# The rows that a one-hot gather reads: two 32-bit parts in place of three 16-bit parts

## What was changed

`z_parts` becomes two fp32r parts (a rounded copy made on ScalarE and the remainder made on VectorE) in place of three bf16 parts, and `pick2` becomes fp32r. A gather has 32 products in place of 48. The four copies of the second part on ScalarE and the four subtractions of the third part on VectorE are gone. Where `pick2` is a weight operand, the upper 16 bits of each element are read as bf16, with a stride of two. On ScalarE a small Exp is issued ahead of the wait for the group logits, and the high part of one weight half (`dense_hi(DENSE + 2)`) moves ahead of that wait too. Some tiles get other addresses.

```diff
         inA = at("inA", A0, [2, KT, T], r32)
-        z_parts = at("z_parts", A0 + 16 * KB, [3, TT, D], bf16)
+        z_parts = at("z_parts", A0 + 16 * KB, [2, TT, D], r32)
         inB = at("inB", A0 + 16 * KB, [2, KT, T], r32)
...
-        pick2 = at("pick2", S0, [2, TT, 3 * SLOTS], bf16)
-        ident_bf = at("ident_bf", S0 + 2 * KB, [P], bf16)
-        fold2 = at("fold2", S0 + 2 * KB + 256, [2, SLOTS])
-        put_parts = at("put_parts", S0 + 2 * KB + 768, [2, PUT_AT + T], r32)
+        pick2 = at("pick2", S0, [2, TT, 3 * SLOTS], r32)
+        ident_bf = at("ident_bf", S0 + 3 * KB, [P], bf16)
+        fold2 = at("fold2", S0 + 3 * KB + 256, [2, SLOTS])
+        put_parts = at("put_parts", S0 + 3 * KB + 768, [2, PUT_AT + T], r32)
...
-            def z_first(g, t):
+            def z_high(g, t):
 
                 act.wait_ge(z_made, 2 * g + t + 1)
                 nc.scalar.activation(z_parts[:, 0, t, g * 512:(g + 1) * 512], z_sb[:, t, g * 512:(g + 1) * 512],
-                                     ACT.Copy).then_inc(z_part0, 1)
-
-            def z_second(g, t):
-
-                act.wait_ge(z_rest, 2 * g + t + 1)
-                nc.scalar.activation(z_parts[:, 1, t, g * 512:(g + 1) * 512], z_sb[:, t, g * 512:(g + 1) * 512],
-                                     ACT.Copy).then_inc(z_part1, 1)
...
-                     F["w_o"] + 1: [lambda: z_first(0, 0), lambda: z_first(0, 1), lambda: x2_square(0, 0), lambda: x2_square(0, 1)],
-                     F["w_o"] + 2: [lambda: z_second(0, 0), lambda: z_second(0, 1), lambda: x2_turned(0), lambda: x2_turned(1)]}
+                     F["w_o"] + 1: [lambda: z_high(0, 0), lambda: z_high(0, 1), lambda: x2_square(0, 0), lambda: x2_square(0, 1)],
+                     F["w_o"] + 2: [lambda: x2_turned(0), lambda: x2_turned(1)]}
...
             x2_square(1, 0)
-            z_first(1, 0)
+            z_high(1, 0)
             x2_square(1, 1)
             x2_turned(2)
             x2_turned(3)
             act.wait_ge(meansq, 4)
             nc.scalar.activation(stat[:, 6:8], stat[:, 4:6], ACT.Sqrt).then_inc(root, 1)
-            z_first(1, 1)
-            z_second(1, 0)
-            z_second(1, 1)
+            z_high(1, 1)
+            act.wait_ge(warm_used, 2)
+            nc.scalar.activation(stat[:, 23:24], stat[:, 23:24], ACT.Exp).then_inc(warm_used, 1)
+            dense_hi(DENSE + 2)
             act.wait_ge(route_for_exp, 1)
             nc.scalar.activation(R["g_exp"], R["g_exp"], ACT.Exp).then_inc(route_exp, 1)
-            dense_hi(DENSE + 2)
             nc.scalar.activation(ident_bf[:, :], ident, ACT.Copy).then_inc(ident_made, 1)
             nc.scalar.activation(minus_ident[:, :], ident, ACT.Copy, scale=-1.0).then_inc(ident_made, 1)
             act.wait_ge(route_for_exp, 2)
             nc.scalar.activation(to_exp, to_exp, ACT.Exp).then_inc(route_exp, 1)
-            act.wait_ge(warm_used, 2)
+            act.wait_ge(warm_used, 3)
             nc.scalar.activation(stat[:, 23:24], stat[:, 23:24], ACT.Silu).then_inc(warm_used, 1)
...
-            def z_remainder(g, t):
+            def z_low(g, t):
 
                 dve.wait_ge(z_made, 2 * g + t + 1)
-                dve.wait_ge(z_part0, 2 * g + t + 1)
+                dve.wait_ge(z_hi, 2 * g + t + 1)
                 half_row = slice(g * 512, (g + 1) * 512)
-                nc.vector.tensor_tensor(z_sb[:, t, half_row], z_sb[:, t, half_row], z_parts[:, 0, t, half_row],
-                                        ALU.subtract).then_inc(z_rest, 1)
-
-            def z_third(g, t):
-
-                dve.wait_ge(z_rest, 2 * g + t + 1)
-                dve.wait_ge(z_part1, 2 * g + t + 1)
-                half_row = slice(g * 512, (g + 1) * 512)
-                nc.vector.tensor_tensor(z_parts[:, 2, t, half_row], z_sb[:, t, half_row], z_parts[:, 1, t, half_row],
-                                        ALU.subtract).then_inc(z_part2, 1)
+                nc.vector.tensor_tensor(z_parts[:, 1, t, half_row], z_sb[:, t, half_row], z_parts[:, 0, t, half_row].bitcast(f32),
+                                        ALU.subtract).then_inc(z_lo, 1)
...
                                 z_scaled(1, 0)
-                                z_third(0, 0)
...
-                    z_remainder(0, 0)
-                    z_remainder(0, 1)
+                    z_low(0, 0)
+                    z_low(0, 1)
...
             z_scaled(1, 1)
-            z_remainder(1, 0)
+            z_low(1, 0)
             dve.wait_ge(sumsq, 8)
             link(nc.vector.tensor_reduce(stat[:, 8:10], stat[:, 0:4].rearrange("p (t g) -> p t g", g=2), AX.X, ALU.add))
             roots[0] += 1
             nc.vector.tensor_scalar(stat[:, 4:6], stat[:, 8:10], 1.0 / D, EPS, ALU.mult, ALU.add).then_inc(meansq, 1)
-            z_third(0, 1)
             dve.wait_ge(root, roots[0])
             link(nc.vector.reciprocal(stat[:, 20:22], stat[:, 6:8]))
-            z_remainder(1, 1)
+            z_low(1, 1)
...
-            z_third(1, 0)
-            z_third(1, 1)
...
             def first_gather(piece):
 
                 c0, c1, bank = FIRST_GATHER[piece]
-                for part_ in range(3):
-                    pe.wait_ge((z_part0, z_part1, z_part2)[part_], TT if c1 <= 4 else 2 * TT)
+                for part_ in range(2):
+                    pe.wait_ge((z_hi, z_lo)[part_], TT if c1 <= 4 else 2 * TT)
                     for t in range(TT):
                         for c in range(c0, c1):
                             last = mm(ps[:, bank, (c - c0) * 2 * SLOTS:(c - c0 + 1) * 2 * SLOTS],
                                       z_parts[:, part_, t, c * P:(c + 1) * P], pick2[:, 0, t, 0:2 * SLOTS],
-                                      start=(part_ == 0 and t == 0 and c == c0), stop=(part_ == 2 and t == TT - 1),
+                                      start=(part_ == 0 and t == 0 and c == c0), stop=(part_ == 1 and t == TT - 1),
                                       skip_group_check=True)
                 last.then_inc(first_gathered, 1)
...
                 for c in tiles:
                     dst = ps[:, 6 + c // 4, c % 4 * 2 * SLOTS:(c % 4 + 1) * 2 * SLOTS]
-                    for k in range(3 * TT):
+                    for k in range(2 * TT):
                         part_, t = k // TT, k % TT
                         last = mm(dst, z_parts[:, part_, t, c * P:(c + 1) * P],
                                   pick2[:, par, t, 0:2 * SLOTS],
-                                  start=(k == 0 and c % 4 == 0), stop=(k == 3 * TT - 1), skip_group_check=True)
+                                  start=(k == 0 and c % 4 == 0), stop=(k == 2 * TT - 1), skip_group_check=True)
...
                 def picked(t, x):
-                    return pick2[:, r, t, x * SLOTS:(x + 2) * SLOTS]
+
+                    upper = pick2[:, r, t, :].bitcast(bf16).rearrange("p (s h) -> p s h", h=2)[:, :, 1]
+                    return upper[:, x * SLOTS:(x + 2) * SLOTS]
```

More of the change, by code:

```diff
@@ L143, in hybrid_moe_kernel @@
         y_hi = at("y_hi", B0 + 4 * KB, [D], r32)
-        y_lo = [at("y_lo0", A0 + 28 * KB, [FF], r32), at("y_lo1", B0 + 30 * KB, [FF], r32)]
         last_hT = at("last_hT", A0, [4, 2, 2 * SLOTS], r32)
@@ L152, in hybrid_moe_kernel @@
         S0 = B0 + 32 * KB
-        pick2 = at("pick2", S0, [2, TT, 3 * SLOTS], bf16)
-        ident_bf = at("ident_bf", S0 + 2 * KB, [P], bf16)
-        fold2 = at("fold2", S0 + 2 * KB + 256, [2, SLOTS])
-        put_parts = at("put_parts", S0 + 2 * KB + 768, [2, PUT_AT + T], r32)
+        pick2 = at("pick2", S0, [2, TT, 3 * SLOTS], r32)
+        ident_bf = at("ident_bf", S0 + 3 * KB, [P], bf16)
+        fold2 = at("fold2", S0 + 3 * KB + 256, [2, SLOTS])
+        put_parts = at("put_parts", S0 + 3 * KB + 768, [2, PUT_AT + T], r32)
         put = put_parts[:, :, PUT_AT:PUT_AT + T]
-        route = at("route", S0 + 2 * KB + 256, [704])
-        minus_ident = at("minus_ident", S0 + KB + 512, [P], r32)
+        route = at("route", S0 + 3 * KB + 256, [704])
         part = at("part", S0, [2, T])
@@ L166, in hybrid_moe_kernel @@
         ln_rstd = at("ln_rstd", S0 + 3 * KB, [T])
-        S1 = S0 + 5 * KB
+        S1 = S0 + 6 * KB
         cst = at("cst", S1, [N_CST])
+        minus_ident = at("minus_ident", S1 + 4 * CST["ones"][0], [P], r32)
         S2 = S1 + (4 * N_CST + 63) // 64 * 64
@@ L171, in hybrid_moe_kernel @@
         S3 = S2 + (4 * N_COLS + 63) // 64 * 64
+        y_lo = [at("y_lo0", S2, [FF], r32), at("y_lo1", B0 + 30 * KB, [FF], r32)]
         route_w = at("route_w", S3, [(KT + 1) * (GROUPS + E)])
@@ L222, in hybrid_moe_kernel @@
             sem, ("conv_step", "ln_sum", "ln_centred", "ln_square", "ln_sumsq", "ln_var", "ln_root", "ln_scaled", "b_silu", "b_hi", "b_lo"))
-        x2_made, z_made, z_part0, z_rest, z_part1, z_part2, zT_turned, zT_made, logits_done = map(
-            sem, ("x2_made", "z_made", "z_part0", "z_rest", "z_part1", "z_part2", "zT_turned", "zT_made", "logits_done"))
+        x2_made, z_made, z_hi, z_lo, zT_turned, zT_made, logits_done = map(
```

(9 more changed lines are left out.)

## What the kernel has to compute

```python
def rms_norm(x, g):
    xf = x.astype(jnp.float32)
    y = xf * lax.rsqrt(jnp.mean(xf * xf, axis=-1, keepdims=True) + EPS)
    return (y * g.astype(jnp.float32)).astype(x.dtype)

x = x + merged @ w_o[l]
z = rms_norm(x, ffn_norm_g[l])
x = x + hierarchical_moe(z, ...)      # then the final rms_norm

def hierarchical_moe(z, w_group, b_group, w_router, b_router, w_gate_up, w_down):
...
    g_logits = (z @ w_group).astype(jnp.float32) + b_group.astype(jnp.float32)
...
    top_p, top_i = lax.top_k(e_probs, TOP_K_IN_GROUP)
...
    y = jnp.zeros_like(z)
    for e in range(N_EXPERTS):
        gate, up = jnp.split(z @ w_gate_up[e], 2, axis=-1)
        y = y + combine[..., e:e + 1] * ((jax.nn.silu(gate) * up) @ w_down[e])
    return y
```

## The kernel as it stood

| | |
|---|---|
| time, median of 3 runs | 864.05 us (864.03 to 865.13) |
| the profiled execution's own time | 864.2 us |
| its span | 862.4 us |
| PE busy | 850.5 us (99%) |
| PEld busy | 753.0 us (87%) |
| DVE busy | 786.3 us (91%) |
| ACT busy | 648.4 us (75%) |
| weights and inputs moved | 270.68 MB, mean 314 GB/s |

### Profiler output for the unedited kernel

One profiled execution on the slowest core, in us unless ns is written; L12 is line 12 of the kernel. 1 busy time (PEld: TensorE's weight loads), 2 busy tenths in 40 slices (PEclk: granted clock), 3 DMA queues, 4 the chain that ended last, 5 costly groups with the idle time before them and its releaser, 6 DMA issues.

```text
span 862.4 us, 14574 instructions
## 1 busy us (share of the span) xinstructions
PE 850.5 (99%) x5734; PEld 753.0 (87%) x5734; DVE 786.3 (91%) x776; ACT 648.4 (75%) x631; POOL 26.8 (3%) x31
## 2 busy tenths in 40 slices
PE   9999999999999999999999999999999999999997
PEld 7999999999889999878788888888888888888875
DVE  6358999999987786789999999999999999999997
ACT  6563424344554366588999999999999999999996
POOL 0110000000000000018000000000000000000000
PEclk9999999999999999999999999999999999999999
DMA  9962555545452349646999999999999999999971
GB/s 355 428 224 98 195 195 195 180 157 177 171 195 98 132 176 421 235 184 264 402 415 430 426 429 429 429 429 428 429 429 429 426 429 431 428 427 429 429 326 49
DMA packets 20743, 270.68 MB, mean 314 GB/s; under 512 B 2272, under 2 KB 2528, under 8 KB 4448
## 3 DMA queue, kind: packets, MB, share of 16 engines
q1 hardware_dynamic: 20144, 268.31, 76.2%
q10 hardware_dynamic: 560, 1.84, 0.5%
HBM read 269.08 MB, written 1.05 MB: 313 GB/s over the span
## 4 chain that ended last, share of the span: by engine, by line
PE 85%; DVE 10%; issue 2%; DMA 1%; ACT 1%; DVEq 0%; ACTq 0%
PE ps L1620 25%; PE ps L1634 13%; PE ps L1434 9%; PE ps L1436 9%; PE ps L1435 9%; PE ps L1605 4%; PE ps L1644 3%; DVE lo L861 3%; DVE conv L960 2%; PE ps L1718 2%; PE ps L1725 1%; PE ps L1401 1%; DVE lo L1136 1%; PE ps L1449 1%; PE ps L1451 1%
## 5 line engine op out<-in xcount | busy, mean ns | idle before, releaser
L1136 DVE TENSOR_TENSOR lo<-raw,hi 128x2048 fp32r<-128x2048 f32 x139 | 313.5, 2296 | 0.4 <-ACT hi L674 0.4
L674 ACT ACTIVATE hi<-raw 128x2048 fp32r<-128x2048 f32 x141 | 264.9, 1916 | 15.4 <-PE ps L1620 15.4
L463 ACT ACTIVATE hi<-raw 128x2048 fp32r<-128x2048 f32 x62 | 118.7, 1914 | 58.5 <-PE ps L1436 37.6
L861 DVE TENSOR_TENSOR lo<-raw,hi 128x2048 fp32r<-128x2048 f32 x61 | 139.4, 2289 | 20.2 <-ACT hi L463 18.9
L1434 PE MATMUL ps<-inA,hi 128*128 128x256 f32 x544 | 155.0, 285 | 1.4 <-DVE lo L861 1.4
L1620 PE MATMUL ps<-hi,xeT 128*128 128x512 f32 x384 | 154.5, 402 | 0.3 <-DVE lo L1136 0.2
L1435 PE MATMUL ps<-inA,hi 128*128 128x256 f32 x544 | 153.9, 283 | 0.0
L1436 PE MATMUL ps<-inA,lo 128*128 128x256 f32 x544 | 153.9, 283 | 0.0
L1620 PE MATMUL ps<-lo,xeT 128*128 128x512 f32 x384 | 150.2, 391 | 0.0
L1136 DVE TENSOR_TENSOR lo_last<-raw,hi_last 128x2048 fp32r<-128x2048 f32 x47 | 107.8, 2295 | 0.0
L1434 PEld LDWEIGHTS ps<-inA,hi 128*128 128x128 f32 x544 | 104.4, 192 | 2.5 <-DVE lo L861 2.4
(11 more groups left out here) (257 smaller groups left out, 1301.7 us busy)
## 6 DMA issues: line engine op xcount, KB each, us to landing
raw<-in_w_experts SPq DMA_DIRECT2D x96, 2048.0 KB, 12.8
raw<-in_w_dense SPq DMA_DIRECT2D x28, 2048.0 KB, 8.0
raw<-in_w_dense SPq DMA_DIRECT2D x3, 1024.0 KB, 11.6
x_sb<-in_x SPq DMA_DIRECT2D x2, 512.0 KB, 3.7
raw<-in_w_dense SPq DMA_DIRECT2D x2, 512.0 KB, 7.2
mem_sb<-in_mem SPq DMA_DIRECT2D x1, 1024.0 KB, 15.4
x_again<-in_x ACTq DMA_DIRECT2D x1, 1024.0 KB, 17.2
out<-x SPq DMA_DIRECT2D x3, 256.0 KB, 2.1
```

The costliest lines, as they stand in the source:

```text
L463: return nc.scalar.activation(conv_half(hi, N), raw_half(slot, h), ACT.Copy)
L674: nc.scalar.activation(expert_half(hi, N0), raw_flat(slot, k % 2), ACT.Copy).then_inc(hi_made, 1)
L861: nc.vector.tensor_tensor(conv_half(lo, N), raw_half(slot, h), conv_half(hi, N).bitcast(f32), ALU.subtract).then_inc(lo_made, 1)
L1136: nc.vector.tensor_tensor(expert_half(lo, N0), raw_flat(expert_slot(m), k % 2), expert_half(hi, N0).bitcast(f32), ALU.subtract).then_inc(l ...
```

## Forecast, written ahead of the run

The prediction took PE to bound the expert stage, with transfers nearly as tight. From 864 us it added 13 us for later gathers and 0.8 us for the first, less 1 us given back: about 877 us, range 869 to 888 us.

## Measured

Run time went up by 1.4%.

| | before | after |
|---|---|---|
| time, median | 864.44 us (864.03 to 865.13, 4 runs) | 876.35 us (874.92 to 878.53, 4 runs) |
| the profiled execution's own time | 864.2 us | 875.23 us |
| its span | 862.4 us | 873.4 us |
| PE instructions, PEld busy | 5734, 753.0 us | 5478, 771.8 us |

The ratio is 1.0141, with a 95% interval of 1.0129 to 1.0153: the kernel is 12 us slower with 256 fewer products. The four executions of the changed kernel are not alike: two took 875.23 and 874.92 us at a mean granted TensorE clock of 0.999, two took 877.47 and 878.53 us at 0.994, and the trace is of the first, so the median lies between the two kinds.

What follows compares the result with a forecast made beforehand.

Steps and rivals of the forecast that it cites:

- That PE is the chain in the expert stage: Expert stage: PE is the chain; half a gather stands in it for 1.36 us, with pairs 29.2 us apart.
- The pace of a product: Gather products: the 32-bit weight load, not the 128 columns, sets the pace, taken as 0.112 us each.
- The term for the 15 later gathers: Later gathers: 32 products take 3.6 us against 2.72 us before, 0.87 us more in each, 13 us in all.
- The first gather: First gather: grows from about 2.8 us to 3.6 us, 0.8 us more.
- What is removed: Removed work: mostly beside the path; one VectorE subtraction may return 0.3 us; 1 us in all, ScalarE's new order included.
- ScalarE's new order: Routing: the earlier table load and high part do not shorten it, as it runs on VectorE; counted within the 1 us.
- The rival by which the kernel would end near 862 us: Gathers: 0.057 us a product, 1.8 us a gather; transfers at 29.2 us a pair hold most gain back; faster had 0.08.
- The rival by which a 32-bit stream needs four passes: Gather products: a 128-column 32-bit stream costs about 0.22 us each, ending near 930 us; no chance of its own given.

## Looking back

### Why the prediction held, and where it did not

The main cause of the 12 us: a gather product's pace is that of its weight load, and a 32-bit load takes about twice as long as a 16-bit one. A half gather on PE's chain was 24 products in 1.36 us before (0.057 us each) and is 16 in 1.74 us after (0.109 us each), in a stage where, from the fourth gather on, every added microsecond of PE is a microsecond of the kernel. The step between expert pairs grew from 29.17 to 29.92 us. That it is not the columns behind the load was shown by streaming 64 columns in place of 128: the pace stayed at 0.107 us and the time at 876.73 us. That it is the width and not the number was shown by the kernel before with the third 16-bit part left out of its gathers, 32 products in place of 48: 863.28 us. That the fixed price is the load's is read from its record, 192 ns against 98 ns. The Trainium skill ("TensorE: Matmul & The Clock Gate", section "Weight-path perf modes — Fast Weight Load (FWL) and DoubleRow") says that the fast way of loading weights is on when 128 weights are loaded and their type is not FP32. The traces agree, if fp32r is counted as FP32: a load's record is 192 ns for the fp32r tiles of this kernel and 98 ns for bf16.

Point by point:

- That PE is the chain in the expert stage, so that added PE time is paid in full. It held from the fourth gather on: with 48 of the 32-bit products in each later gather the time rose by 26.5 us, and 15 times 1.74 us are 26.1 us. Ahead of it, where VectorE's `lo` (the low parts of the weights) stand on the chain for 13 us before, the third gather's added time did not show at all.
- The pace of a product, forecast at 0.112 us from loads of 32-bit tiles with few columns behind them (0.115 and 0.105 us). It measured 0.109 us. The term for the 15 later gathers was forecast at 13 us (0.87 us each). They cost about 10.8 us: 0.76 us each, 9.2 us over twelve pairs, about 0.8 us each for the second and the sixteenth, and nothing for the third. This term was too large by about 2 us, most of it by the price and 0.8 us by the one gather that was free.
- The first gather, forecast 0.8 us dearer, was 0.94 us dearer.
- What is removed (four copies of the second part of z on ScalarE and four subtractions of the third on VectorE), forecast to give back 1 us in all. This step missed: the first gather began 0.1 us earlier in the trace of after than in that of before. The traces do not fix the size, as the same point moves by as much on its own: it came at 384.4 us, and not 385.10 us, in the kernel with 32 products of 16-bit loads, whose code is that of before up to there. The subtraction that held up the last addition to x is gone, but the addition then waited 0.53 us for the last products with `w_o` and began at 375.99 us, against 376.19 us before. The two subtractions during the first gather were beside the path, as VectorE waits for that gather anyway. Another 0.3 us came back in two `lo` ahead of the first expert products, for a reason that stays open.
- ScalarE's new order (a small exponential that loads its table early, and one weight's high part moved ahead of a wait) was forecast to be of no use to the routing, and it was of none. But that the routing runs on VectorE alone holds only while ScalarE is in time: with this order in the kernel before, VectorE waited 0.82 us for ScalarE's exponential, and the first gather began 0.4 us later. The time was 864.62 us against 864.0 us, a ratio with 1 in its interval.
- The rival by which the kernel would end near 862 us had two steps: a product would take 0.057 us, and a second limit would hold back most of the gain. The first fell. The second was seen in the kernel with 32 products of 16-bit loads: 863.28 us. But the prediction named the transfers for it, from their share of 1.02 of the time. It was VectorE, busy for 380.00 of 380 us in that run and itself in need of 29.16 us for a pair; ScalarE, which reads what the transfers bring, has no wait for a load among its waits in that stage.
- The rival by which a 32-bit stream needs four passes, near 930 us, did not come: a product took 0.109 us, not 0.22 us, and half the columns changed it by 0.002 us.

So the forecast of 877 us met the 876.35 us in part by luck. In the traces, which differ by 11.0 us, the later gathers cost about 2 us less than forecast, and the opening, up to the first expert products that wait for VectorE, cost 0.5 us where the forecast had a gain of 0.2 us (0.8 us for the first gather, 1 us given back). The medians differ by 12 us, and not by 11, because only the changed kernel had executions with a lowered clock: 877.47 and 878.53 us at a mean granted clock of 0.994, against 875.23 and 874.92 us at 0.999. All 19 executions of the kernel before that were timed beside the experiments had 0.998 or 0.999. The forecast had no such term. Where the clock fell in those two is not on record; in the kernel with 64 columns it was at 0.50 from 388 to 393 us, in the first gather and behind it.

### What to carry to other kernels

Price a matmul with few columns by its weight load, and read that from a run of loads with little behind them: below the load's time the columns are free, and a change that saves products by doubling the width of their weights can lose. Before cutting work on the engine that holds the chain, look for a second engine that is busy for the whole of the window; here VectorE stood at the same 29.16 us for each pair, so that a cut was worth 0.7 us of the 14 us in PE's sum, while an addition was paid in full.

### What the runs showed of the hardware

- 128 x 128 fp32r weight loads with 64 or 128 columns behind each follow one another every 0.107 and 0.109 us; bf16 loads with 128 columns every 0.057 us.
- Reading bf16 weights with a stride of two, as the upper halves of 32-bit elements, costs next to nothing: the loads of `pick2` with 128 columns behind them have a median record of 97 ns, against 96 ns packed before, and four products take 0.24 us on the chain in both. The four products ahead of them, with few columns, take 0.10 us in place of 0.08 us.
- TensorE's granted clock fell to the lower level in the run with 64 columns: 1.00 until 386 us, 0.50 from 388 to 393 us, 1.00 again from 394 us, behind the routing, in which PE has few products (busy for 3.67 of the 4 us from 380 us, and without a product for the last 0.9 us before the gather, as in the changed kernel). It made that run's first gather 1.8 us longer. In the trace of the changed kernel the clock stayed at 1.00 from 376 to 399 us, and in the kernel before with 32 products of 16-bit loads too, though PE had been busy there for 3.58 of the same 4 us.
- The mean clock of an execution tells the two kinds apart: 0.994 to 0.996 in all four executions with 64 columns, 0.994 in two of four of the changed kernel and in one of two with 48 of the 32-bit products, and 0.997 to 0.999 in every execution with 16-bit gathers. Within one kernel, the lower mean went with 2.2 to 3.6 us more.
